# Output projection of a decoder layer: a seven-product form in place of the plain product

## The edit

The output projection becomes seven products on quadrants of 512, in the order P1, P6, P5, P7, P4, P3, P2, four k-steps of four token tiles each: 28 steps `l`. The sums of hidden rows S1 to S4 are made by GpSimd, the sums of weights by VectorE. Each step's operands are split on the way: ScalarE the high part (two copies of 512 columns), VectorE the low part of the hidden rows, GpSimd that of the weights, in rotating sets of buffers; steps 24 to 27 have buffers of their own and come earlier in the engines' order (`M_CONV`). VectorE adds each product's result into `FACC` from PSUM. Tokens 0 to 511 are complete after P4, tokens 512 to 1023 after P3 and P2. The order of the following norms on ScalarE, VectorE and GpSimd is rewritten, and the first six splits of network 2's weights stand among the steps. At the mixer's entry GpSimd does the first `u_gate` ahead of the first four low parts, and in period 0 the three sums of pair 1 after the four low parts `A11`, `A22`, `A12` and `S4`.

```diff
-OUT_KS = [0, 5, 1, 2, 3, 4, 6, 7]
+M_TAIL = {"P2": 2}
+M_CONV = (*range(13), 24, 13, 25, 14, 15, 16, 26, *range(17, 24), 27)
+def m_set(l):
+    return {0: 4, 1: 5, 24: 6, 25: 7, 26: 8, 27: 0}[l] if l < 2 or l > 23 else l % 4
...
@@ TensorE
+                for l in range(N_M):
+                    q, m = l // 4, l % 4
+                    banks, tail = (MB, XB)[q % 2], M_TAIL.get(OUT_ORDER[q], 1)
+                    if 4 - tail <= m < 3:
+                        continue
+                    if m < 3:
+                        ready(l)
+                    for t in range(4):
+                        if m == 0:
+                            bank_free(q, t)
+                        if m < 3:
+                            last = block(banks[t], m_set(l), t, m == 0, False)
+                            continue
+                        for x in range(l - tail + 1, l + 1):
+                            if t == 0:
+                                ready(x)
+                            last = block(banks[t], m_set(x), t, False, x == l)
+                        last.then_inc(y_done, 1)
...
@@ ScalarE
+                elif l > 5 and m == 3:
+                    act.wait_ge(y_done, 4 * (l // 4 - 1) + 4)
+                elif l > 5:
+                    act.wait_ge(m_step, M_STEP_0 + 3 * (l // 4 - 1) + m + 1)
+                A(m_h[s][:, 0, :], m_hidden(l), ACT.Copy)
+                A(m_h[s][:, 1, :], m_weights(l), ACT.Copy).then_inc(m_hi, 1)
...
@@ VectorE
+            def out_lo(l):
+                s = m_set(l)
+                dve.wait_ge(m_hi, nth(l))
+                TT_(m_l[s][:, 0, :], m_hidden(l), m_h[s][:, 0, :], ALU.subtract).then_inc(mh_lo, 1)
...
+            for m in range(4):
+                weight_sum(0, m), weight_sum(1, m)
+                if m < 2:
+                    out_lo(2 + m)
+                elif m == 2:
+                    out_lo(4)
+            for l in M_CONV[nth(4):nth(23)]:
+                out_lo(l)
+                if l == 5:
+                    for m in range(4):
+                        weight_sum(2, m)
+                elif l == 9:
+                    for m in range(4):
+                        weight_sum(3, m)
+                if l in (6, 10, 14, 18, 22):
+                    for t in range(4):
+                        mix_drain(OUT_ORDER[(l - 6) // 4], t)
+            post(0, 1), out_lo(27), post(1, 1), pre(0), post(2, 1), pre(1), post(3, 1)
             for t in range(4):
-                mix_drain(0, t)
...
+                mix_drain("P3", t)
+            pre(2), pre(3)
+            for t in range(4):
+                mix_drain("P2", t)
             x_rest(1, "B11")
-            post(6, 1)
+            post(4, 1)
             x_rest(1, "B21")
...
+            post(5, 1), post(6, 1), pre(4), post(7, 1), pre(5), pre(6), pre(7)
             front_rest(1)
...
@@ GpSimd
-            for name in ("A11", "A12", "S2", "S1"):
-                mix_rest(0, name)
             pool.wait_ge(rank_hi, 3)
             pool.wait_ge(unit_free[1], 2)
             u_gate(0)
+            for name in ("A11", "A12", "S2", "S1"):
+                mix_rest(0, name)
...
-                if ahead:
+                if ahead and j:
                     mix_sum(j + 1, "S1")
                     mix_sum(j + 1, "S3")
                     mix_sum(j + 1, "S2")
+                if ahead:
                     mix_rest(j + 1, "A11")
...
                 if here:
                     mix_rest(j, "S4")
+                if j == 0:
+                    mix_sum(1, "S1")
+                    mix_sum(1, "S3")
+                    mix_sum(1, "S2")
...
+            for m in range(2):
+                hidden_sum("S1", m), hidden_sum("S2", m)
+            out_lo(0), out_lo(1)
+            for m in range(2, 4):
+                hidden_sum("S1", m), hidden_sum("S2", m)
+            out_lo(2), out_lo(3)
+            for m in range(4):
+                out_lo(4 + m), hidden_sum("S3", m)
+            for m in range(4):
+                out_lo(8 + m), hidden_sum("S4", m)
+            for l in M_CONV[nth(11):nth(16)]:
+                out_lo(l)
+            out_lo(26), out_lo(17), front_forms(1, 0, 3), out_lo(18), front_forms(1, 3, 6)
+            for l in range(19, 23):
+                out_lo(l)
```

More of the change, by code:

```diff
@@ L287, with nth, m_drained, s_made @@
 CT_KS = [7, 3, 0, 1, 2, 4, 5, 6]
-OUT_KS = [0, 5, 1, 2, 3, 4, 6, 7]
+N_M = 4 * len(OUT_ORDER)
+M_TAIL = {"P2": 2}
+M_STEP_0, W_SUM_0 = KT - 1, KT - 1
+M_CONV = (*range(13), 24, 13, 25, 14, 15, 16, 26, *range(17, 24), 27)
+def nth(l):
+    return M_CONV.index(l) + 1
+def m_set(l):
+    return {0: 4, 1: 5, 24: 6, 25: 7, 26: 8, 27: 0}[l] if l < 2 or l > 23 else l % 4
+def m_drained(name, t):
+    return DRAINED[name] + (2 * t + 2 if name == "P7" else t + 1)
+def s_made(name, m):
+    return {"S1": 2 * m + 1, "S2": 2 * m + 2, "S3": 9 + m, "S4": 13 + m}[name]
 POOL_TILES = (1, 3, 5)
@@ L360, in build @@
         FACC = at("FACC", 112, [P, TT * D])
-        HW = [at(f"HW{half}", kb, [P, KT, 2, HALF], FR) for half, kb in enumerate((112, 144))]
+        HR = at("HR", 144, [P, 2, KT, HALF])
+        HS = {f: at(f"H{f}", kb, [P, 4, HALF]) for f, kb in {"S1": 64, "S2": 72, "S3": 16, "S4": 24}.items()}
+        WQ = {f: at(f"W{f}", kb, [P, 4, HALF]) for f, kb in {"B11": 112, "B12": 120, "B22": 176, "B21": 208}.items()}
+        WT = at("WT", 80, [P, 3, 4, HALF])
+        m_h = [at(f"m_h{s}", kb, [P, 2, HALF], FR) for s, kb in enumerate((192.25, 200.25, 0, 8, 128, 136, 64, 72, 16))]
+        m_l = [at(f"m_l{s}", kb, [P, 2, HALF], FR) for s, kb in enumerate((196.25, 108, 4, 12, 132, 140, 68, 76, 20))]
+        WT4 = at("WT4", 216, [P, 2, HALF])
         XT = at("XT", 112, [P, 4, 4, HALF])
@@ L370, in build @@
         x_row = at("x_row", 168, [P, 2, HALF])
-        o_raw = at("o_raw", 176, [P, 2, D])
-        o_h = [at(f"o_h{k}", kb, [P, D], FR) for k, kb in enumerate((72, 0, 8, 16, 24, 64, 192.25, 200.25))]
-        o_l = [at(f"o_l{k}", kb, [P, D], FR) for k, kb in enumerate((76, 4, 12, 20, 28, 68, 196.25, 108))]
         xt = at("xt", 184, [P, 2, D])
@@ L381, in build @@
         gP = at("gP", 44, [P, D])
-        hf = at("hf", 200.25, [P, 2, 512])
         XF = {f: (at(f"{f}h", kb, [P, 4, HALF], FR), at(f"{f}l", kb + 8, [P, 4, HALF], FR))
@@ L458, in build @@
               [BANK["Z"][0], BANK["W"][0], BANK["W"][1], BANK["Y"][1]] for f in FILLS}
-        OUTB = [[PG[:, 0, 0:512], PG[:, 0, 512:1024]], [PG[:, 1, 0:512], PG[:, 1, 512:1024]],
-                [PU[:, 0, 0, :], PU[:, 0, 1, :]], [PU[:, 1, 0, :], PU[:, 1, 1, :]]]
         XB = [PU[:, 0, 0, :], PU[:, 0, 1, :], PU[:, 1, 1, :], PU[:, 1, 0, :]]
         YB = [PG[:, 0, 0:512], PG[:, 0, 512:1024], PG[:, 1, 0:512], PG[:, 1, 512:1024]]
-        MIXB = [OUTB[0], OUTB[1], OUTB[3], OUTB[2]]
+        MB = [YB[0], YB[1], YB[3], YB[2]]
         def form_source(name, par):
@@ L476, in mix_source, with m_hidden, m_weights, fourth @@
             return raw[:, k:k + 4, f:f + P]
+        def m_hidden(l):
+            m = l % 4
+            name = OUT_ORDER[l // 4]
+            if name in ("P1", "P2"):
+                return HR[:, 1, m + (4 if name == "P2" else 0), :]
+            if name == "P4":
+                return HR[:, 0, 4 + m, :]
+            return HS[MIX_FORM[name]][:, m, :]
+        def m_weights(l):
+            m = l % 4
+            name = OUT_ORDER[l // 4]
+            if name in ("P1", "P2", "P3"):
+                return WQ[PRODUCTS[name][1]][:, m, :]
+            if name == "P4":
+                return fourth(m)
+            return WT[:, {"P5": 0, "P6": 1, "P7": 2}[name], m, :]
+        def fourth(m):
+            return WT[:, 1, m, :] if m < 2 else WT4[:, m - 2, :]
         def quadrant(x, name):
@@ L498, in build @@
         o_full = [sem("o_full0"), sem("o_full1")]
-        o_hi, o_lo = sem("o_hi"), sem("o_lo")
+        m_hi, mw_lo = sem("m_hi"), sem("mw_lo")
         unit_done = sem("unit_done")
@@ L505, in build @@
         g_free = [sem("g_free0"), sem("g_free1")]
-        h_hi, h_lo = sem("h_hi"), sem("h_lo")
+        hs_sum, mh_lo = sem("hs_sum"), sem("mh_lo")
         gate_full = [sem("gate_full0"), sem("gate_full1")]
@@ L546, in build @@
         second_full = [sem("second_full0"), sem("second_full1")]
+        m_step, wt_sum = scaled, c_sum
+        quarter_full = {"B11": (o_full[0], 16), "B12": (o_full[1], 16), "B22": (second_full[0], 32),
+                        "B21": (second_full[1], 32)}
         gt_full = [sem("gt_full0"), sem("gt_full1")]
@@ L577, in wide, with out_quarter @@
                              (w_raw[:, par, 4:8, :], va[:, 4:8, ds(ca, 2 * P)])])
[L579 to L583, removed]
+            def out_quarter(form):
+                k, c = 4 * (int(form[1]) - 1), HALF * (int(form[2]) - 1)
+                sp.dma_start(WQ[form][:, :, :], omv[:, k:k + 4, c:c + HALF]).then_inc(quarter_full[form][0], 16)
             def residual(q, src, t):
@@ L886, in _ @@
                     sp.wait_ge(sq_sum, KT - 1)
-                    oraw(0)
```

(168 more changed lines are left out.)

## The program it belongs to

```python
def token_mixer(h, w_mix_in, ...):
    z = h @ w_mix_in                      # (1024 x 1024) @ (1024 x 7184)
    ...                                   # gated linear attention -> y_gla, convolution -> y_conv
    gate_a, gate_b = jnp.split(jax.nn.sigmoid(gates), 2, axis=-1)
    return (gate_a * y_gla + gate_b * y_conv) @ w_mix_out      # (1024 x 1024) @ (1024 x 1024)

x = x + rms_norm(m, mix_post_g)                                # then the pre-norm of FFN 2
```

## The kernel as it stood

| what | before |
| --- | --- |
| the profiled execution | 2283.87 us |
| its span in the trace | 2282.0 us |
| TensorE busy | 2257.2 us (99%) |
| VectorE busy | 1586.8 us (70%) |
| ScalarE busy | 880.2 us (39%) |
| GpSimd busy | 907.4 us (40%) |
| granted TensorE clock, mean | 0.998 |

### Its profile

The page is one execution under the profiler, slowest core; times in us unless marked ns, Lnnn a source line. Parts: engine busy times, 40 slices in busy tenths (PEclk is TensorE's granted clock), DMA queues, the critical chain, the costliest instruction groups (busy, mean ns, idle before and its releaser), DMA issues.

```text
span 2282.0 us, 29796 instructions
## 1 busy us (share of the span) xinstructions
PE 2257.2 (99%) x10620; PEld 1873.9 (82%) x10620; DVE 1586.8 (70%) x1916; ACT 880.2 (39%) x1321; POOL 907.4 (40%) x641
## 2 busy tenths in 40 slices
PE   8999999999998999999999999999999999999998
PEld 5888888888886888898998987888888888888887
DVE  8866666677878877698787828542686666658677
ACT  5433333343564343344344432412443333334443
POOL 3455555200438877612122154224464545440002
PEclk9999999999999999999999999999999999999999
DMA  5333333466842343321121143535232424238576
GB/s 158 112 96 110 97 109 98 170 190 209 274 150 74 93 139 102 127 78 57 56 68 45 47 166 139 183 112 175 84 92 86 120 86 121 85 102 266 159 222 231
DMA packets 235284, 290.28 MB, mean 127 GB/s; under 512 B 11568, under 2 KB 160816, under 8 KB 232368
## 3 DMA queue, kind: packets, MB, share of 16 engines
q1 hardware_dynamic: 232464, 283.71, 39.2%
q10 hardware_dynamic: 2720, 5.24, 0.6%
HBM read 212.36 MB, written 76.55 MB: 127 GB/s over the span
## 4 chain that ended last, share of the span: by engine, by line
PE 67%; DVE 1%; POOL 1%; issue 1%; ACT 0%; DMA 0%; POOLq 0%; DVEq 0%; ACTq 0%
PE PU L930 7%; PE PU L932 6%; PE PU L931 6%; PE PU L1106 4%; PE PU L1107 4%; PE PU L1105 4%; PE PU L1010 4%; PE PU L1012 3%; PE PU L1011 3%; PE PU L1256 2%; PE PU L1257 2%; PE PU L1258 2%; PE PG L1106 2%; PE PG L1107 2%; PE PG L1105 2%; PE PG L1348 1%
## 5 line engine op out<-in xcount | busy, mean ns | idle before, releaser
L3122 POOL TENSOR_TENSOR ws<-pw,ws 128x512 fp32r<-128x512 f32 x168 | 243.7, 1454 | 215.5 <-ACT ws L1622 185.4
L930 PE MATMUL PU<-XH,w_h 128*128 128x512 f32 x576 | 229.2, 398 | 0.5 <-issue 0.5
L3122 POOL TENSOR_TENSOR ws<-s_sum,ws 128x512 fp32r<-128x512 f32 x122 | 159.6, 1317 | 174.0 <-ACT ws L1622 174.0
L932 PE MATMUL PU<-XH,w_l 128*128 128x512 f32 x576 | 224.6, 390 | 0.0
L931 PE MATMUL PU<-XL,w_h 128*128 128x512 f32 x576 | 224.2, 389 | 0.0
L3202 POOL TENSOR_SCALAR st<-st 128x1 f32<-128x1 f32 (+1 forms) x40 | 16.9, 423 | 477.8 <-ACT junk L1558 195.2
L2448 DVE TENSOR_TENSOR f_l<-f_raw,f_h 128x1024 fp32r<-128x1024 f32 x110 | 139.4, 1272 | 57.7 <-ACT f_h L1801 57.6
L1801 ACT ACTIVATE f_h<-f_raw 128x1024 fp32r<-128x1024 f32 x110 | 116.5, 1060 | 144.2 <-PE PG L1258 54.9
L1622 ACT ACTIVATE ws<-s_sum 128x512 fp32r<-128x512 f32 x123 | 75.3, 630 | 246.1 <-DVE s_sum L2302 141.4
L1622 ACT ACTIVATE ws<-pw 128x512 fp32r<-128x512 f32 x172 | 107.1, 628 | 153.6 <-PE PU L1107 150.2
L2324 DVE TENSOR_TENSOR u<-PU,u 128x512 f32<-128x512 f32 x80 | 55.3, 691 | 148.0 <-PE PU L1107 148.0
(11 more groups left out here) (503 smaller groups left out, 6345.2 us busy)
## 6 DMA issues: line engine op xcount, KB each, us to landing
pw<-in_ffn_w_in SPq DMA_DIRECT2D x86, 512.0 KB, 5.8
f_raw<-f_d SPq DMA_DIRECT2D x154, 256.0 KB, 3.1
f_raw<-in_ffn_w_out SPq DMA_DIRECT2D x132, 256.0 KB, 4.3
w_raw<-in_w_mix_in SPq DMA_DIRECT2D x56, 512.0 KB, 4.8
f_d<-s_buf SPq DMA_DIRECT2D x22, 1024.0 KB, 5.0
f_d<-hid SPq DMA_DIRECT2D x21, 512.0 KB, 2.6
x_d<-FACC SPq DMA_DIRECT2D x16, 512.0 KB, 3.2
gate_d<-tmp SPq DMA_DIRECT2D x14, 512.0 KB, 3.4
```

What stands on the lines that cost most here:

```text
L930: pe.matmul(dst, hi(k), xh(k), start=(n == 0), stop=False)
L932: last = pe.matmul(dst, lo(k), xh(k), start=False, stop=(n == KT - 1))
L3122: PT(ws[:, i, 1, :, :], form_source(name, par), ws[:, i, 0, :, :], ALU.subtract).then_inc(form_lo, 1)
```

## Expected

TensorE was taken to bound the kernel at the entry and in the projection. Gains of 10.9 and 4.2 us, together 15.1, less charges of 4 and 3 left 8.1 us: 2276.7, predicted as 2277 us, range 2269 to 2285.

## Measured

Run time went up by 0.87%.

The changed kernel takes 2304.95 us, median of four runs (2303.57 to 2306.34), against 2284.86 us before (2284.41 to 2286.47). The ratio is 1.0087, 95% interval 1.0075 to 1.0099: 20.1 us slower, where 2277 us was forecast. The span of the profiled run went from 2282.0 to 2303.5 us.

| stretch of TensorE's work | before | after | difference |
| --- | --- | --- | --- |
| up to the first matmul of the attention's levels | 1016.8 | 1020.2 | +3.4 |
| from there to the first matmul of the output projection | 521.1 | 521.6 | +0.5 |
| from there to the second network's first transposes | 87.1 | 102.0 | +14.9 |
| from there to the end | 657.0 | 659.7 | +2.7 |

A forecast was written before the change was run, and what follows sets the result against it.

The forecast's parts named there:

- The charge of 4 us for a stall in the projection: Ahead of P6: VectorE and GpSimd owe 15.6 us of instructions in turns against P1's 10.9; 4 us lost.
- The credit of 4.2 us at the entry: Mixer entry: GpSimd makes pair 1's first low part before three sums, shortening TensorE's 6.0 us wait; 4.2 us gained.
- The charge of 3 us for the norms: Opening of the second network: norms of tokens 0 to 511 have only P3 and P2, 21.8 us; 3 us lost.
- The removed matmuls: Output projection: 336 matmuls instead of 384, 48 fewer at 0.227 us each; 10.9 us gained if operands arrive in time.
- The slower side: Projection and second network: strict alternation, P6 and P5 losing about 7 us each, last-four-tile norms 6 more; 2290 us, slower 0.10.

The follow-up runs named there:

- all three losses cut away: Changed kernel with GpSimd's old entry order, its projection low parts and hidden sums, and norms of tokens 0 to 511, cut to 64 columns: 2275.22 us.

## Looking back

### Why the prediction was wrong

Forecast were 2277 us, in a range of 2269 to 2285; measured were 2304.95. Three terms of the sum failed. The charge of 4 us for a stall in the projection was by far too small: 18.0 us were measured. The credit of 4.2 us at the entry had the wrong sign: 3.4 us were lost. The charge of 3 us for the norms was too small: a wait of 7.8 us and a slower start of the second network behind it were measured.

**The main cause.** The seven-product form took 48 matmuls (10.9 us) from TensorE and gave VectorE and GpSimd 32 sums, 24 of them within the projection, and the splits of nearly all 28 steps in the same stretch. Both engines read two SBUF tiles in nearly all of these instructions, and take turns: VectorE's low part took 1.55 to 1.78 us (medians) instead of 0.69. With GpSimd's share of that work cut to an eighth of its columns, that median was 0.69 us again with VectorE's list unchanged, and the kernel took 2285.73 us, 19.2 us less. That is the largest part of the 29.7 us that lie between the changed kernel and one with all three losses cut away (2275.22 us). With only the sums cut and all splits kept it took 2292.39 us. Of the loss in the changed kernel, 11.6 us are TensorE's waits inside the products, and by estimate about 4 us more are matmuls at 1.2 GHz behind the two longest of them.

**The removed matmuls: right.** 10.9 us were forecast; with the three losses cut away the projection took 76.2 us up to the transposes, against 87.1 before.

**The entry: wrong in sign.** The prediction credited 4.2 us for making the first low part of pair 1 ahead of three sums, because TensorE waited 6.0 us for it. It followed GpSimd and TensorE and left out ScalarE. ScalarE runs in order: it stood 8.69 us at the high parts of the sums now made last, and the copy that frees a PSUM bank for P4 stood behind them. TensorE's wait became 7.3 us, and the attention's levels began 3.4 us later. With the old order back they began 2.4 us earlier in the trace; the time, 2302.48 us (2300.15 to 2305.87), does not separate from the changed kernel's by itself, but all five traces with the new order begin the levels 2.2 us or more after the three with the old one.

**The stall in the projection: the mechanism right, its size and places wrong.** The prediction saw that the two engines take turns, summed 15.6 us of instructions against P1's 10.9, and charged 4 us, once. Measured were 11.6 us of waits and 6.4 us by which TensorE's own work in the stage grew, 18.0 together. On VectorE's low parts TensorE waited 2.0 us ahead of P6, 4.2 us more inside it and 1.1 us in P1. Two things were left out. In P4 it waited 4.3 us on GpSimd, whose low parts for P4's last two steps came directly behind six splits of the next network's weights in its program, 9.4 us of work; how much of this their place alone would cost was not tested. And behind the waits of 3.2 and 3.3 us TensorE ran at 1.2 GHz for about twenty matmuls.

**The norms: the mechanism right, the size wrong.** 3 us were charged for tokens 0 to 511 having 21.8 us of matmuls to hide behind instead of 43.5. Their chain, squares, two reciprocal roots, residual, store and pre-norm, takes 27 us from the first square in both kernels. The wait was 7.8 us, and the transposes after it ran at the lower clock, a granted 0.50 in the window of 1640 to 1645 us; with these norms cut to 64 columns the kernel took 2294.73 us, 10.2 us less. The chain's length could have been read from the trace of before: 1574.21 to 1601.79.

**The slower side.** The prediction's way to end slower, 2290 us, was strict turns that cost P6 and P5 about 7 us each, and a delay of 6 us by the norms of the last four tiles. The turns came, and the stage lost 18.0 us, but P5 had no wait. The delay by norms came too, but from the first four tiles, tokens 0 to 511: behind it no wait in the second network's transposes is over 1.2 us. The entry's loss, which no sentence had, came on top.

### What to carry to other kernels

When a change takes matmuls away and adds elementwise work, count for each product the instructions of VectorE and GpSimd that read two SBUF tiles together, as one queue: here 1.7 us for one of each. A stretch of work that was hidden behind TensorE has its length in the trace of before; compare it with the TensorE work that is left, not with the work taken away. Before an instruction is moved back on one engine, look at every engine that waits for it, and at what stands behind that wait in its program.

### What the runs showed of the hardware that was not expected

In one trace the clock also fell where TensorE had hardly waited. With all three cuts, sixteen matmuls with one column each at 1428.6 us, after an idle time of only 0.22 us, were followed by eight matmuls at about 0.43 us, and the window after them shows a granted clock of 0.66:

```profile
1430.00:1435.00 5.00, 5.00 (x18) 4.06 (x19) 2.96 (x10) 2.60 (x2) 2.27 (x2) 0.66 0.61 209
```

In the other seven traces the clock stayed at 1.00 over the same sixteen matmuls and behind them. That run's projection started 2.0 us later than in the kernel before, by estimate about 1.5 us of it from this place. Why it fell in one run and not in the others is open.
